# Padding the rows of the normalised activations from 258 to 264 floats

**Profile.** The page is one execution under the profiler, slowest core; times in us unless marked ns, Lnnn a source line. Parts: engine busy times, 40 slices in busy tenths (PEclk is TensorE's granted clock), DMA queues, the critical chain, the costliest instruction groups (busy, mean ns, idle before and its releaser), DMA issues.

```text
span 768.5 us, 12320 instructions; the slowest of 8 cores (765.7 to 768.5 us)
## 1 busy us (share of the span) xinstructions
PE 673.9 (88%) x4713; PEld 623.1 (81%) x4713; DVE 552.1 (72%) x892; ACT 422.0 (55%) x704; POOL 332.3 (43%) x276
## 2 busy tenths in 40 slices
PE   3879969998989999999999999996799797787775
PEld 2768848787879999999999997896788786686674
DVE  3687999534894568656555555659987589889885
ACT  4655114446663586455555557574555755655653
POOL 1679973004850246543453234267415333233231
PEclk9999989998999899999999999997999999999999
DMA  8833106022322446655555553634536556566550
GB/s 228 276 135 138 55 0 200 1 72 72 87 70 57 165 166 219 204 181 168 200 184 201 181 195 134 220 125 170 196 113 220 201 200 228 198 226 225 207 215 28
DMA packets 21851, 122.19 MB, mean 159 GB/s; under 512 B 2304, under 2 KB 5632, under 8 KB 8608
## 3 DMA queue, kind: packets, MB, share of 16 engines
q1 hardware_dynamic: 21792, 121.40, 46.9%
HBM read 120.86 MB, written 0.52 MB: 158 GB/s over the span
## 4 chain that ended last, share of the span: by engine, by line
PE 47%; DVE 35%; ACT 7%; issue 7%; DMA 2%; POOL 2%; SPq 0%; DVEq 0%; ACTq 0%; POOLq 0%
PE ps L570 40%; DVE wl L1367 9%; DVE tG L1597 6%; DVE acc L1421 5%; ACT wh L1030 2%; DMA raw<-wstream 2%; ACT tC L1277 1%; PE ps L581 1%; PE ps L582 1%; DVE tC L1603 1%; PE ps L692 1%; DVE u L1684 1%; DVE tC L1605 1%; DVE tU L1582 1%; PE ps L776 1%
## 5 line engine op out<-in xcount | busy, mean ns | idle before, releaser
L429 POOL TENSOR_TENSOR wl<-raw,wh 128x1024 fp32r<-128x1024 f32 x66 | 161.9, 2457 | 275.6 <-ACT wh L1030 275.6
L1030 ACT ACTIVATE wh<-raw 128x1024 fp32r<-128x1024 f32 x208 | 217.2, 1050 | 34.9 <-PE ps L570 25.6
L1367 DVE TENSOR_TENSOR wl<-raw,wh 128x1024 fp32r<-128x1024 f32 x142 | 186.8, 1318 | 49.1 <-ACT wh L1030 48.9
L581 PE MATMUL ps<-hx,wh 128*128 128x260 f32 (+1 forms) x480 | 122.6, 292 | 6.4 <-DVE u L1682 3.9
L570 PE MATMUL ps<-hx,wh 128*128 128x258 f32 (+1 forms) x704 | 126.7, 282 | 0.0
L582 PE MATMUL ps<-hx,wl 128*128 128x260 f32 (+1 forms) x480 | 121.8, 290 | 0.0
L570 PEld LDWEIGHTS ps<-hx,wh 128*128 128x128 f32 x704 | 108.2, 189 | 0.1
L581 PEld LDWEIGHTS ps<-hx,wh 128*128 128x128 f32 x480 | 93.8, 195 | 8.2 <-issue 4.1
L570 PE MATMUL ps<-hx,wl 128*128 128x258 f32 (+1 forms) x352 | 98.7, 280 | 0.0
L582 PEld LDWEIGHTS ps<-hx,wl 128*128 128x128 f32 x480 | 93.8, 195 | 1.0
L1277 ACT ACTIVATE tC<-tG,par 128x256 f32<-128x256 f32 (+1 forms) x44 | 24.1, 548 | 93.6 <-DVE tG L1597 51.3
(11 more groups left out here) (244 smaller groups left out, 1694.8 us busy)
## 6 DMA issues: line engine op xcount, KB each, us to landing
raw<-wstream SPq DMA_DIRECT2D x103, 1024.0 KB, 5.0
bm<-bias SPq DMA_DIRECT2D x16, 320.0 KB, 3.0
xold<-xw SPq DMA_DIRECT2D x2, 896.0 KB, 18.4
xnew<-xw SPq DMA_DIRECT2D x4, 384.0 KB, 11.0
x<-xw SPq DMA_DIRECT2D x8, 129.0 KB, 3.4
raw<-wstream SPq DMA_DIRECT2D x2, 512.0 KB, 9.5
maskr<-kmask SPq DMA_DIRECT2D x1, 640.0 KB, 15.7
wspr<-wsp SPq DMA_DIRECT2D x1, 512.0 KB, 3.5
```

The lines of the kernel that those rows point to most:

```text
L429: pool.tensor_tensor(wl[:, t % NW, :], raw[:, t // 2 % ND, t % 2 * 1024:(t % 2 + 1) * 1024], wh[:, t % NW, :].bitcast(F32), ALU.subtract). ...
L581: pe.matmul(out, w[0][wslice], h, start=first, stop=False)
L1030: act.activation(wh[:, t % NW, :], raw[:, t // 2 % ND, t % 2 * 1024:(t % 2 + 1) * 1024], ACT.Copy).then_inc(w_hi, 1)
L1367: dve.tensor_tensor(wl[:, t % NW, :], raw[:, t // 2 % ND, t % 2 * 1024:(t % 2 + 1) * 1024], wh[:, t % NW, :].bitcast(F32), ALU.subtract).t ...
```

**Old kernel.**

| | before |
|---|---|
| time, median of 3 runs | 772.14 us (770.54 to 791.8) |
| the profiled execution's span, slowest core | 768.5 us (cores 765.7 to 768.5) |
| busy: TensorE, VectorE, ScalarE, GpSimd | 673.9, 552.1, 422.0, 332.3 us |
| the chain that ended last | TensorE 47%, VectorE 35%, ScalarE 7% |
| granted TensorE clock, mean of the profiled core | 0.969 |
| first and last matmul on `hx` | 274.3 and 757.5 us |

**Task.**

```python
for layer in range(2):
    h = rms_norm(x, mix_norm_g[layer])
    x = x + (conv_attn_mixer if layer == 0 else gmlp_mixer)(h, ...)
    h = rms_norm(x, ffn_norm_g[layer])
    x = x + conv_ffn(h, w_gate[layer], w_up[layer], ...)

def conv_ffn(h, w_gate, w_up, dw_w, dw_b, w_down):      # D 1024 -> 2816 -> 1024
    g = causal_dwconv(h @ w_gate, dw_w, dw_b)            # 3 taps
    return (silu(g) * (h @ w_up)) @ w_down

def gmlp_mixer(h, ...):
    u, v = split(gelu(h @ w_in)); v = layer_norm(v)      # 1024 -> 2 x 2048
    return (u * (mix of v over positions)) @ w_out
```

**Patch.** Each row of `hx` is laid out 264 floats long (1,056 bytes) in place of 258 (1,032 bytes); the last 6 floats of a row are never written or read. The tile begins 96 bytes lower, over the end of the tile `kl0`, and the scratch tiles behind it (`sq`, `ssum`, `t1`) begin 288 bytes higher. No instruction, wait, column range or order is edited. Columns keep their numbers, so the up branch still begins 8 bytes after the start of a row.

```diff
+ROW = 264
...
-        hx = at("hx", r_k + 8 * WIN, [P, KB, 2, MIX], F32R)
-        r_n = r_k + 8 * WIN + 8 * KB * MIX
+        r_x = r_k + 8 * WIN - 96
+        hx = at("hx", r_x, [P, KB, 2, ROW], F32R)
+        r_n = r_x + 8 * KB * ROW
         sq = at("sq", r_n, [P, 2, MIX])
         ssum = at("ssum", r_n + 2080, [P, MIX])
         t1 = at("t1", r_n, [P, 2, OWN + 2])
```

**Outcome.** About level: a run takes 0.43% more time than it did.

The kernel became slower: 774.29 us (median of 15 runs) against 771.7 us (15 runs), a ratio of 1.0043 with a 95% interval of 1.0029 to 1.0058, that is 2.2 to 4.5 us. The forecast was 771 us, slightly faster or nothing; 774.29 lies inside its range, but on the other side.

A forecast was written before the change was run, and what follows sets the result against it. TensorE was taken to bound FFN 0, VectorE to have more work in FFN 1. With a fraction of a microsecond from the gate and nothing from the writes, the forecast was 771 us, range 763 to 775.

The forecast's parts named there:

- TensorE bounds FFN 0: FFN 0: TensorE is busy 40.00 us in a stretch of 40 at full clock, so it bounds the time.
- FFN 1 hides such a thing: FFN 1: TensorE is busy 39.30 of 50 us, VectorE 45.32, so a shorter matmul is mostly lost in waits.
- alignment to 32 bytes hardly explains: FFN 0's gate matmuls: blocks with two of three and with none aligned take 0.36 and 0.37 us; aligned would be 0.35.
- about nothing happens, 771 us: Whole kernel, likeliest case: a fraction of a microsecond from the gate, nothing from the writes into hx, 771 us.
- The price of the other side: All 2,016 matmuls with hx moving: one more step of 7 ns from badly placed reads, 14 us at most, 786 us.
- a gain of up to 7 us: Alignment as whole difference: FFN 0 gate 3.2 us, up to 2.1 on up, later stages perhaps 2; 765 us; chance a third.

**Why the prediction was wrong.**

The main cause of the slower kernel: `hx` is what TensorE streams against the weights in FFN 0, for the gate and the up branch. With rows of 264 floats the `hx` rows lie at other distances, modulo 256 bytes, from the weights that are loaded beside them, and the same matmuls then follow one another more slowly ("pace" is the step from one start to the next). With the rows padded and everything else left, the stretch of FFN 0 goes from 180.33 to 182.54 us; with the whole change it is 182.53. That the addresses alone do it is shown by chains of the same matmuls with no other engine at work: the gate's rows paced at 119.8 ns before and 120.6 after, the up branch's at 117.8 and 120.6. Why the distance counts is not shown by any run.

- **That TensorE bounds FFN 0 and every ns of a matmul there counts in full** was right: it stayed busy for 40.00 of 40 us, at full clock, and the stretch grew by the sum of its steps. **That FFN 1 hides such a thing** was right too: there VectorE has the most work (45.31 of 50 us). The mean step rose from 121.5 to 122.7 ns in gMLP's u with FFN 1, and yet the two took 249.5 us after and 249.4 before.
- **That alignment to 32 bytes hardly explains why the gate matmuls paced at 120 ns and the down projection's at 113** was right as far as it went: two blocks of `hx` with different alignment took 0.36 and 0.37 us. Nor does the start of a row within 64 bytes set the pace: chains that begin on a multiple of 64 bytes paced at 113.3, 117.8, 118.7 or 120.0 ns.
- **That therefore about nothing happens, 771 us,** is the step that failed. From "the start of a row modulo 32 does not set the pace" it went to "addresses do not set the pace", left the 7 ns between two kinds of matmul without a cause, and put the gate matmuls at a fraction of a microsecond of gain and the up matmuls at nothing, where they lost 0.8 and 1.2 us (528 x 1.46 and 528 x 2.26 ns). The cause was an address, but a relative one. With only the weight tiles moved by 96 bytes against all others (modulo 256), and no instruction of the down projection changed, its matmuls went from 113 to 120 ns, and FFN 0 from 180.33 to 184.25 us. The down projection's hidden rows lie 192 bytes beyond the weights, modulo 256, for every matmul, and there that pair settles at 113.3. Rows of 258 floats put the 16 `hx` rows at 16 different distances (steps of 8 bytes); rows of 264 put them at 8 (steps of 32 bytes). In the order of the change these pace worse together: gate from 119.95 to 121.41 ns, up from 117.98 to 120.24. The order counts as well: with the same 8 distances in another order the gate took 120.53 ns. Which single distances are to blame was not worked out.
- **The price of the other side** was over-sized: the way to a slower end was named as one more step of 7 ns on all 2,016 matmuls with `hx` moving, 14 us. It was 1.5 ns on the gate and 2.3 ns on the up matmuls of FFN 0, 2.2 us in all with the borders, and 0.2 us in gMLP's v, where `hx` is the weights. A third was given to a gain of up to 7 us, and no way was named to a loss of 2 to 4. That 774.29 us lies between the 763 and 775 us that were given is owed to the width of that range.

The measured loss is 2.2 to 4.5 us; 2.4 of it is found, which lies within that interval. Whether there is more is not told from the scatter of the runs: with the rows padded alone the whole time grew by a ratio of 1.0021 (1.0006 to 1.0036), less in the middle than the change's 1.0043 (1.0029 to 1.0058), but the intervals overlap. The scratch tiles carry none of it that could be seen: moved as in the change, with the tile 256 bytes lower, the ratio was 0.9988 (0.9951 to 1.0026), which leaves room for 2 us.

The Trainium skill, in "TensorE: Matmul & The Clock Gate" (part 2, what each phase is for), says that the streamed operand and the weight load have two independent read ports and that loading the next tile's weights does not take read bandwidth from the running matmul. Whatever the ports do, the two are not independent in time here: with TensorE alone at work, the place of the weights against the streamed row changed the pace of a pair of 256 columns between 113.3 and 120.0 ns.

**What to carry to other kernels.**

Where TensorE is full and every matmul has its own weight load, the place of the moving rows against the weights, modulo 256 bytes, is worth some 6% of a float32r matmul of 256 columns here (113.3 to 120.0 ns, single layouts up to 122.6); the longer rows, though a multiple of 32 bytes, were no faster for it. It is no rule to lay out by: the same addresses settled at 113.3 or 117.8 ns. Whoever pads or moves a tile measures the step from start to start in a stretch without waits, which tells 0.1 us apart where whole runs scatter by some us. Two groups of like matmuls at a different pace are a question to settle before a layout is changed.

**What the runs showed of the hardware.**

- In float32r, with a weight load for each matmul, most steps of FFN 0 repeat to about 1 ns from block to block and from core to core (gate before, median: 118/123/119 119/121/123 ... ns; the standard deviation of a step is 0.8 ns on the mean, 2.4 at most).
- Chains of 256 columns paced between 113.3 and 122.6 ns with nothing but addresses changed, chains of 258 between 116.7 and 122.2, at the full granted clock (1.0 on all cores). A distance of 0 gave 120.0 in six of six places.
- A move of all distances by 256 bytes leaves the pace as it was (up 117.97 against 117.98 ns).
- A chain may settle at either of two paces with the same addresses: distance 144 at 113.3 in one measurement and at 118.6 in another, distance 192 on one core at 117.8 early in a run and at 113.3 late in it.
- What ran before a block can be seen in its first steps: with the rows padded alone, the down projection's first five took up to 123 ns (before up to 118), and from the sixth on 113.
